# Moving the sample's work and the weight loads in a hybrid decoder layer: conv taps in three parts, weights ahead of the sample's rows, an earlier read of v's bank, norm factors spread by transposing

**Profile.** How to read it: one execution, slowest core, us unless ns; L and a number is a source line. 1 busy time by engine, 2 the same in 40 slices (tenths; PEclk the granted TensorE clock), 3 DMA queues, 4 the chain that set the end, 5 groups by cost and what they waited for, 6 DMA issues and landing times.

```text
span 397.3 us, 7314 instructions; the slowest of 8 cores (389.0 to 397.3 us)
## 1 busy us (share of the span) xinstructions
PE 334.9 (84%) x2418; PEld 168.3 (42%) x2418; DVE 241.5 (61%) x466; ACT 163.7 (41%) x350; POOL 72.7 (18%) x135
## 2 busy tenths in 40 slices
PE   0389397877999968995999999887999999979991
PEld 0234154434575434442554444333554444444540
DVE  0823633488997622368799731487698731578965
ACT  3543133694131332496152333870262214871322
POOL 5701560102300420101200331001101301001011
PEclk9999798998999987999899999995999999999997
DMA  7996999999996392992310179973000549400014
GB/s 194 269 269 199 287 265 242 193 243 242 241 181 126 102 318 48 235 277 34 81 52 0 69 203 158 243 227 54 0 2 1 209 119 235 180 2 0 2 53 159
DMA packets 26484, 59.75 MB, mean 150 GB/s; under 512 B 3280, under 2 KB 12128, under 8 KB 26432
## 3 DMA queue, kind: packets, MB, share of 16 engines
q1 hardware_dynamic: 17856, 39.26, 34.4%
q0 software_dynamic: 7728, 19.34, 23.5%
q10 hardware_dynamic: 864, 0.69, 0.6%
HBM read 57.38 MB, written 12.34 MB: 175 GB/s over the span
## 4 chain that ended last, share of the span: by engine, by line
PE 58%; DVE 15%; DMA 12%; issue 7%; SPq 3%; ACT 2%; DVEq 1%; ACTq 1%; POOL 0%; POOLq 0%
PE pb L410 30%; PE pb L498 13%; DMA stg<-w_in 6%; PE pb L422 3%; DMA ud<-ubuf 3%; PE pb L524 2%; PE pb L442 2%; DVE p L1008 2%; DMA u<-uds 2%; DMA u<-ud 2%; SPq L382 2%; PE pb L398 1%; DVE hT L968 1%; PE pb L510 1%; DVE cb L1034 1%
## 5 line engine op out<-in xcount | busy, mean ns | idle before, releaser
L410 PE MATMUL pb<-hT,win 128*128 128x512 bf16 x800 | 191.0, 395 | 8.9 <-DVE cvh L1036 6.5
L410 PEld LDWEIGHTS pb<-hT,win 128*128 128x128 bf16 x800 | 78.6, 101 | 106.9 <-issue 27.8
L498 PE MATMUL pb<-wout,u 128*128 128x512 bf16 x256 | 57.1, 379 | 0.8 <-DVE u L1080 0.5
L804 ACT ACTIVATE yq<-stg 128x1024 bf16<-128x1024 f32 x17 | 18.0, 1059 | 56.2 <-DVE stg L1103 56.2
L498 PEld LDWEIGHTS pb<-wout,u 128*128 128x128 bf16 x256 | 24.7, 98 | 30.9 <-issue 3.0
L999 DVE TENSOR_REDUCE nmx<-pb 128x2 f32<-128x512 f32 x32 | 20.6, 686 | 21.5 <-PE pb L433 21.4
L1103 DVE TENSOR_TENSOR stg<-stg,pb 128x512 f32<-128x512 f32 x34 | 22.8, 685 | 13.5 <-PE pb L498 13.1
L771 ACT ACTIVATE p<-pb,nmx 128x256 bf16<-128x256 f32 x64 | 29.9, 503 | 2.6 <-DVE nmx L999 2.5
L398 PE MATMUL pb<-idb,xh 128*128 128x128 bf16 x136 | 12.1, 241 | 22.2 <-DVE xh L948 22.2
L1094 DVE SCALAR_TENSOR_TENSOR stg<-stg,rs,gfin 128x1024 f32<-128x1024 f32 (+1 forms) x18 | 21.9, 1223 | 10.4 <-POOL rs L1323 10.3
L1320 POOL TENSOR_SCALAR rs<-ss 128x1 f32<-128x1 f32 x17 | 5.0, 291 | 122.9 <-ACT yq L804 122.9
(11 more groups left out here) (146 smaller groups left out, 421.3 us busy)
## 6 DMA issues: line engine op xcount, KB each, us to landing
stg<-xp SPq DMA_DIRECT2D x16, 512.0 KB, 13.2
xpr<-xp SPq DMA_DIRECT2D x14, 512.0 KB, 9.7
stg<-w_in SPq DMA_DIRECT2D x13, 512.0 KB, 12.6
yp<-stg POOLq DMA_DIRECT2D x12, 512.0 KB, 3.2
u<-ud SPq DMA_DIRECT2D x27, 135.0 KB, 4.7
win<-w_in POOLq DMA_DIRECT2D x3, 1024.0 KB, 35.1
stg<-w_mem SPq DMA_DIRECT2D x4, 512.0 KB, 13.8
wout<-w_out POOLq DMA_DIRECT2D x1, 2048.0 KB, 43.0
```

What stands on the lines that cost most here:

```text
L410: i = pe.matmul(p[:], lhsT=win[:, c, k, :], rhs=hT[b % 2][:, k, :], start=(k == 0), stop=(k == 7))
L498: i = pe.matmul(banks[t, half][:], lhsT=o[:, k, t * 128:(t + 1) * 128], rhs=wout[:, k, half * 512:(half + 1) * 512], start=(k == 0), stop= ...
L804: act.activation(out=yq[2], in_=x_res((b, t))[0], func=AF.Square, accum_out=ss2[:, n % 4:n % 4 + 1]).then_inc(c_sq2, 1)
```

**Timings so far.**

| what | value |
| --- | --- |
| time, median of 3 runs | 401.91 us (401.82 to 402.31) |
| time of the profiled execution | 398.91 us |
| its span, slowest core (5) | 397.3 us (cores 389.0 to 397.3) |
| TensorE busy | 334.9 us (84%) |
| VectorE busy | 241.5 us (61%) |
| ScalarE busy | 163.7 us (41%) |
| GpSimd busy | 72.7 us (18%) |
| mean DMA rate | 150 GB/s |

**Computes.**

```
h = rmsnorm(x, g_norm);  proj = h @ w_in              # 1024 -> 3200 = 25 chunks of 128 columns
bg, cg, v, za, ab, gb, zb, q, zx = split(proj)
out_a = bg * (dwconv3(cg * v) + b) * silu(za)
u     = ab * sigmoid(gb)
out_b = silu(layernorm(dwconv31(u) + b)) * silu(zb)
out_x = cross_attn(q, mk, mv) * silu(zx)              # 4 heads of 64, 256 memory tokens
y     = rmsnorm(x + concat(out_a, out_b, out_x) @ w_out, g_final)
# prompt: zero conv history, mk and mv = rmsnorm(mem) @ w_mem_k, w_mem_v
# sample: histories and K, V are inputs
```

**Patch.**

- The taps of the 31-tap convolution are built by GpSimd in three instructions, each after a piece of u is sent out, where before one instruction built them ahead of the first tiles' norm factors.
- SyncE issues all 13 staged chunks of w_in before the rows of the sample and the memory tokens. The second memory tile loads into the idle `yy` buffer.
- TensorE turns the sample's and memory's rows after the last zb projection of block 0. ScalarE's squares and VectorE's scaling of them move back too.
- In block 1 the sample's convolution moves behind the q projections, the sums of its norm behind zb 0, the spreading of its norm factors behind the prompt's first convolution.
- The sample's norm works in the space of `pT`, no longer in `szb`, `yy` and `p`; the waits that protected those go.
- The read of v's bank (`cg * v`) is split off from the three-tap convolution; for j = 0 it goes ahead of the last score maximum.
- LayerNorm's factors are spread over partitions by a transpose of the broadcast column, not by a matmul with the fp32 identity.
- w_out is issued right behind the twelve late chunks; the sample's K and V, and g_final, wait for it.

```diff
-            return xpr[n % 2][:], d_x[n % 2], 16 * (n // 2)
+            if n == 6:
+                return x_first[3], d_x[3], 32
+            return xpr[n % 2][:], d_x[n % 2], 16 * (n // 2 - (n > 6 and n % 2 == 0))
...
-                        i = pe.matmul(p[:, t * 128:(t + 1) * 128], lhsT=lnt[:, t, col:col + 1].to_broadcast([128, 128]), rhs=idf[:],
-                                      start=True, stop=True)
+                        i = pe.transpose(out=p[:, t * 128:(t + 1) * 128], in_=lnt[:, t, col:col + 1].to_broadcast([128, 128]), identity=idf[:])
...
                 project(b, "gb", 2)
-                if b == 1:
-                    conv_s()
                 project(b, "ab", 2)
-                if b == 0:
-                    transposes("s", 0, 0)
...
                 project(b, "q", 0)
                 project(b, "q", 1)
-                if b == 0:
-                    transposes("m", 0, 0)
                 if b == 1:
-                    ln_stats_s()
+                    conv_s()
...
                 if b == 0:
+                    transposes("s", 0, 0)
+                    transposes("m", 0, 0)
                     transposes("m", 0, 1)
                     for key, chunks in S_BANKS[:3]:
                         project_s(key, chunks)
...
-            def conv_a(b, j):
+            def conv_a_in(b, j):
+
                 bv = cb[:, 0:514]
...
                 dve.tensor_copy(out=bv[:, 0:2], in_=cvh[:, j, :])
                 on.wait_ge(c_cg, by3(b, j))
                 on.wait_ge(*full("v", b, j))
                 n = step(dve.tensor_tensor(out=bv[:, 2:514], in0=th[j % 2][:], in1=bank_of("v", b, j)[:], op=ALU.mult))
                 on.wait_ge(v_self, n)
                 dve.tensor_copy(out=cvh[:, j, :], in_=bv[:, 512:514]).then_inc(v_cgv, 1)
+
+            def conv_a(b, j):
...
                 y_bf16(b, 1)
+                conv_a_in(b, 0)
                 score_max(b, 3)
                 turned_p(b, 1)
+                norm_p(b, 2)
                 if nxt:
                     copy_h(*nxt[0])
-                norm_p(b, 2)
...
+            def taps(j):
+
+                on.wait_ge(d_cst, 16)
+                on.wait_ge(g_w4, j)
+                c = slice(C_WC4 + 32 * j, C_WC4 + 32 * j + 32)
+                pool.tensor_tensor(out=w4[:, 32 * j:32 * j + 32, :], in0=cst[:, C_E4:C_E4 + 32].unsqueeze(1).to_broadcast([128, 32, 32]),
+                                   in1=cst[:, c].unsqueeze(2).to_broadcast([128, 32, 32]), op=ALU.mult).then_inc(g_w4, 1)
...
-            for i in range(5):
+            for i in range(13):
                 load_w(i)
             load_x("s", 0, 0)
-            for i in range(5, 8):
-                load_w(i)
             load_x("m", 0, 0)
             load_x("m", 0, 1)
-            for i in range(8, 17):
+            for i in range(13, 17):
                 load_w(i)
```

More of the change, by code:

```diff
@@ L210, in build_nc @@
         us32 = acc[:, 0:384].rearrange("p (j w) -> p j w", w=128)
-        szb_s = szb_t[:, 0, 0:384].rearrange("p (j w) -> p j w", w=128)
-        yy_s = yy_t[:, 0, 0:384].rearrange("p (j w) -> p j w", w=128)
-        yq_s = p_t[:, 0, 0:768].rearrange("p (a j w) -> p a j w", a=2, j=3)
+        pT_home = stg[:].rearrange("p a b -> p (a b)")[:, 4096:6144]
+        szb_s = pT_home[:, 0:384].rearrange("p (j w) -> p j w", w=128)
+        yy_s = pT_home[:, 384:768].rearrange("p (j w) -> p j w", w=128)
+        yq_s = pT_home[:, 768:1152].bitcast(BF16).rearrange("p (a j w) -> p a j w", a=2, j=3)
         cb_s = cb[:, 0:480].rearrange("p (j s w) -> p j s w", j=3, s=16)
@@ L249, in x_tile, with x_before @@
                 return x_first[n], d_x[n], 16
-            return xpr[n % 2][:], d_x[n % 2], 16 * (n // 2)
+            if n == 6:
+                return x_first[3], d_x[3], 32
+            return xpr[n % 2][:], d_x[n % 2], 16 * (n // 2 - (n > 6 and n % 2 == 0))
+        def x_before(n):
+            return {4: 0, 5: 1, 6: 3, 7: 5, 8: 4}.get(n, n - 2)
         def x_res(k):
@@ L354, in full, with u_out @@
             return filled, fill_at[key]
[L358 to L365, removed]
+        def u_out(e, on, b, j):
+            if b == S:
+                on.wait_ge(v_s, DVE_S["glu"])
+                e.dma_start(out=uds_v[:, j, :], in_=ubuf_s[:, j, :]).then_inc(d_uw[j], 16)
+            else:
+                on.wait_ge(v_glu, by3(b, j))
+                e.dma_start(out=ud_v[:, j, 30 + 512 * b:30 + 512 * b + 512], in_=ubuf[:, j, :]).then_inc((d_uw if b else d_uw0)[j], 16)
         def u_in(e, on, b):
@@ L414, in conv @@
                 p = free_bank(on, "conv", b, j)
-                on.wait_ge(g_w4, 1)
+                on.wait_ge(g_w4, j + 1)
                 if b == 0:
@@ L550, in ln_spread_s @@
                 for n in range(2):
-                    i = pe.matmul(p[:, n * 128:(n + 1) * 128], lhsT=lnt_s[:, 0, 2 + n:3 + n].to_broadcast([128, 128]), rhs=idf[:], start=True, stop=True)
+                    i = pe.transpose(out=p[:, n * 128:(n + 1) * 128], in_=lnt_s[:, 0, 2 + n:3 + n].to_broadcast([128, 128]), identity=idf[:])
                 fills(i, "s_ln")
@@ L619, in tensor_program @@
                 if b == 1:
-                    ln_spread_s()
+                    ln_stats_s()
                 project(b, "zb", 1)
@@ L631, in tensor_program @@
                 conv(b, 0)
+                if b == 1:
+                    ln_spread_s()
                 scores(b, 1)
@@ L730, in gate_b @@
                     on.wait_ge(v_outb, by3(b - 1, j))
-                if b == 1:
-                    on.wait_ge(v_s, DVE_S["outb"])
                 on.wait_ge(*full("zb", b, j))
@@ L763, in exps @@
                     on.wait_ge(*full("pt", b - 1, t + 2))
-                    if b == 1:
-                        on.wait_ge(*full("s_lnst"))
                 if b:
@@ L776, in conv_out @@
                 if b == 0:
-                    on.wait_ge(v_xh, 4)
+                    on.wait_ge(v_xh, 7)
                     on.wait_ge(*full("ht", "p", 0, 3))
@@ L834, in gates_s @@
             def gates_s():
-                on.wait_ge(v_outb, by3(0, 2))
+                on.wait_ge(*full("o", 0, 1))
                 on.wait_ge(*full("s_zb"))
@@ L845, in conv_out_s @@
             def conv_out_s():
-                on.wait_ge(*full("pt", 0, 2))
+                on.wait_ge(*full("o", 0, 1))
                 on.wait_ge(*full("s_conv"))
@@ L867, in exps_s @@
                                accum_out=lsum_s[:, g:g + 1]).then_inc(c_exps, 1)
+            act.dma_start(out=idf[:], in_=ident_d[:, :]).then_inc(d_idf, 16)
             act.dma_start(out=cst[:], in_=cols[:, :]).then_inc(d_cst, 16)
-            act.dma_start(out=idf[:], in_=ident_d[:, :]).then_inc(d_idf, 16)
             on.wait_ge(g_set, 1)
@@ L878, in scalar_program @@
                 cast_w(i)
-            square_x("s", 0, 0)
             for b in range(4):
@@ L888, in scalar_program @@
                     out_square(S, 0)
-                for k in PREP[5:7] if b == 0 else nxt[:2]:
-                    square_x(*k)
+                if b:
+                    for k in nxt[:2]:
+                        square_x(*k)
+                copy_q(b, 0)
+                copy_q(b, 1)
                 if b == 1:
                     conv_out_s()
-                copy_q(b, 0)
-                copy_q(b, 1)
                 gate_x(b, 0)
                 gate_x(b, 1)
-                if b == 1:
-                    ln_silu_s()
                 for j in range(3):
@@ L901, in scalar_program @@
                 if b == 0:
+                    for k in PREP[4:7]:
+                        square_x(*k)
                     front_s()
@@ L912, in scalar_program @@
                         copy_cg(b, 0)
+                    if b == 1 and t == 0:
+                        ln_silu_s()
                 exps(b, 3)
@@ L1016, in turned_p @@
                     on.wait_ge(*full("o", b - 1, 1))
+                if b == 1:
+                    on.wait_ge(v_s, DVE_S["outb"])
                 on.wait_ge(*full("pt", b, t))
@@ L1028, in conv_a @@
                     on.wait_ge(v_self, own[0])
-                else:
-                    on.wait_ge(d_small[3], 16)
                 dve.tensor_copy(out=bv[:, 0:2], in_=cvh[:, j, :])
@@ L1036, in conv_a @@
                 dve.tensor_copy(out=cvh[:, j, :], in_=bv[:, 512:514]).then_inc(v_cgv, 1)
+            def conv_a(b, j):
+                bv = cb[:, 0:514]
+                if b == 0 and j == 0:
+                    on.wait_ge(d_small[3], 16)
                 n = step(dve.tensor_scalar(out=acc[:], in0=bv[:, 0:512], scalar1=cst[:, C_WCA + 3 * j:C_WCA + 3 * j + 1],
@@ L1205, in vector_program @@
                         cast_w(7 + j)
-                        if j == 0:
-                            scale_x("s", 0, 0)
                     if j == 1 and b - 1 in GROUP:
@@ L1213, in vector_program @@
                 if b == 0:
+                    cast_w(10)
+                    cast_w(11)
+                    cast_w(12)
```

(44 more changed lines are left out.)

**Forecast.** The prediction took TensorE, busy 84% of the span, as the bound, if VectorE can keep up. Terms of 6 + 4.5 + 3 + 1.5 = 15 us, less 2 us for collisions, gave 389 us, range 382 to 396 us.

**Outcome.** The kernel now needs 3.7% less time.

The changed kernel takes 387.32 us (median of 4 runs, 383.93 to 388.39) beside 401.87 us before: a ratio of 0.9625 with a 95% interval of 0.9563 to 0.9687, so 14.6 us or 3.7% less. The profiled execution took 383.93 us, its slowest core 382.4 us; that is the quickest of the four, so rows of it are read for order and waits, and times are taken from the runs. Every ratio compares a kernel with the kernel before in the same session, and leaves out executions in which the cores of one half of the chip ran longer at a clearly lower granted clock than the others.

The account below looks back on a forecast made before the run.

Parts of the forecast that it names:

- 7.5 us for two parts: Early read of v's bank in every block, 3 us, and block 1's wait for the sample's shifted u, 4.5 us.
- 5.5 us for all the rest: Block 0's load order, 6 us, and the spreading in four blocks, 1.5 us, less 2 us for new collisions.
- 2 us for collisions: Taken off: w_out competes with the late chunks, and the sample's norm falls into the attention stage.
- its term: Every block: reading v's bank early removes TensorE's 6.5 us wait; half counted, 3 us, as VectorE does the same work.
- the term of 4.5 us: Block 1: three projections now lie in TensorE's 5.0 us wait for the sample's shifted u; nearly all goes.
- Block 0's 6 us: Block 0: weights loaded first let projections run on; the 7.10 us go, DMA wins back only 3.8 us; 6 us counted.
- the gap of 7.10 us: Block 0: TensorE's standstill before the first memory tile is turned, claimed to go with weights loaded first.
- 1.5 us was counted: Spreading in each of four blocks: a transpose halves 1.78 us, saving 0.9 us each; VectorE's chain hides part.
- The forecast's strongest rival: Late chunks land later, sample's norm delays block 1's attention, gaps only move: about 404 us; chance of slower 0.03.

**Why the prediction was right, and which terms were off.**

The forecast was 389 us within 382 to 396 us, and the kernel took 387.3 us. Direction and size held, but the size was in part luck. The forecast counted 7.5 us for two parts, the early read of v's bank and the later place of the sample's convolution; undone one at a time they cost 10.3 and 6.6 us, 16.9 us together. It counted 5.5 us for all the rest (block 0, the spreading, less 2 us for collisions); with the two parts undone together the kernel took 1.0064 of the time before (1.0027 to 1.0101), so the rest lost some 2.6 us. The two errors nearly cancel.

**The main cause is the early read of v's bank, and its term was far too small.** The forecast gave it 3 us: half of the 6.5 us that TensorE waited, as VectorE was thought to be the limit and TensorE nearly always on the chain of waits (it has 58% of the chain that ended last in the kernel before). Put alone on the kernel before, it gave 10.7 us (402.3 to 391.6 us); taken out of the changed kernel it cost 10.3 us (387.3 to 397.6 us). Two things were left out of the term. Each of the two long waits on the profiled core, 2.95 us in blocks 1 and 2, was followed by one or two projections at or near half clock (3.19 to 3.60 us). With the late read put back the wait in block 2 of the slowest core was 3.79 us and the next two projections took 3.57 and 3.60 us instead of 1.89, with a granted clock of 0.63 over those 14 us; with the early read it was 1.00, and the stretch was 8.24 us shorter. And while TensorE ran slowly VectorE waited for it (1.64 and 2.70 us there in the kernel before), so VectorE was not the limit at that point; it was held up by the same bank. A projection takes 1.89 us at the one level of the clock and 3.57 us at the other. The Trainium skill, "TensorE: Matmul & The Clock Gate", Part 1, says of the clock that "the default state is throttled, and activity releases the throttle", with 1.2 and 2.4 GHz as its levels. The trace agrees with the two levels, by these times.

**The sample's convolution behind the q projections: the mechanism was right, the term of 4.5 us too small.** Moving it back cost 6.6 us. The 5.0 us wait for the shifted u came back, and the clock was left out here too: between the output projections of blocks 0 and 1 the granted clock fell from 1.00 to 0.93 on that run's slowest core, and the same matmuls kept TensorE busy 4.1 us longer.

**Block 0's 6 us mostly didn't come.** The forecast said that the gap of 7.10 us goes. The projections did close up (all thirteen end near 46 us, where before the last ended near 58 us), but the chain behind them was left out: ScalarE squares the sample's rows only after the last zb gate, then GpSimd, VectorE and TensorE pass each of three tiles on in turn, with 4.14 and 1.98 us of idle TensorE. Then the first cg projection waited 5.86 us on the profiled core for the first of the late chunks (the part of w_in that GpSimd's own DMAs bring), which GpSimd had asked for 6 us later than before (60.35 beside 54.26 us). The output projection of block 0 started 2.6 us earlier in the median core, and 1.2 us later on the slowest core; two executions of the same program of block 0 differed by 1.5 us in that median, so little of the 2.6 us is certain. The late request is not the whole reason. With two of the squares and GpSimd's issues moved forward the first late chunk was asked for 6.7 us earlier than in the changed kernel, in the median over the cores, and landed 1.8 us earlier, with DMA's share at 1.04 and over from 60 us on. So the DMA rate is the likelier limit; the timed gain of that run (385.4 beside 387.3 us) is within its uncertainty. The 2 us that the forecast took off for collisions stood in part for w_out among the late chunks. GpSimd asked for w_out at 62.59 us, where the kernel before did at 76.69 us, but no run put it back, so what it costs is not shown. For the other part, the sample's norm in the attention stage, the trace has a new wait of 2.8 us for ScalarE's exponentials in block 1, and no run separates it either.

**The spreading: 1.5 us was counted, 1.3 us measured (0.9968 of 402 us), with an interval from a gain of 3.2 us to a loss of 0.6 us**, so a gain is not shown. The instructions halve as estimated, 64 to 32 at 273 to 275 ns. The Trainium skill, "TensorE: Matmul & The Clock Gate", Terms, calls the transpose mode four times faster for FP32; here it was 1.9 times (7.8 to 4.1 us), and the measurement decides. In blocks 1 and 2 the output projections take 0.9 us each back, in waits for VectorE, as the forecast held for its part; block 3 keeps 0.5 us.

**The other side.** The forecast's strongest rival was that the late chunks land later, the sample's norm delays attention, the gaps only move and the time is 404 us. Part of it is seen: with the two parts above undone, the rest of the change does just that, at 1.0064 of the kernel before, although the late chunks do not land later in the median of the cores (75.9 beside 76.3 us; on the profiled core the projection that needs the first one began at 80.59 beside 77.65 us). It lost because those two parts close gaps that nothing else fills. The part of the changed kernel that still moves is at the ends of blocks 1 and 2, where the output projection waits 3.8 us for VectorE, and there the forecast was right that VectorE takes something back: 1.4 and 2.1 us of 9.1 and 5.4.

What stays open: what sets the landing of the late chunks; whether they and the two memory tiles can both be early, since the one run on it traded one wait for another; and how the smaller parts (taps, sample's home, w_out's place, the order of VectorE's norm of the weights) share what is left, which was not tried apart.

**What to carry to other kernels.**

Price a wait of TensorE by what comes behind it as well: the projections up to the next full clock, and the engines that those projections feed. In a ring of banks look for the read that frees a bank late for no reason of its own, and move that read alone, not the work behind it. When work is moved back in one engine's program, follow every other thing that stands behind it in the programs of the engines that hand it on, DMA issues too; and when a request is moved forward, look whether the landing follows it.

**What the runs showed of the hardware that was not expected.**

The cores of one launch pay differently for the same wait. In block 2 of the kernel before, core 0 waited 2.95 us for v's bank and had one projection at half clock (3.53 us), the next at 1.89 us; core 5 waited the same 2.95 us and had two (3.57 and 3.60 us). With the late read put back, cores 2 and 4 took 274.9 and 275.8 us from the start of block 0's output projection to the end, at mean granted clocks of 0.938 and 0.937; the other six took 267.9 to 269.9 us at 0.955 to 0.972. In the changed kernel seven cores took 259.8 to 261.6 us and core 3, with the lowest clock (0.964 beside 0.971 to 0.977), 268.2 us. The slowest core sets the time, so half clock that only some cores meet can still be paid in full. Not all of the spread between the cores is of this kind: the start of block 0's output projection differs between them by 10.1 us with the late read put back (114.3 to 124.4 us) and by 8.8 us in the changed kernel, and why is not shown.
